# Softmax probabilities scaled in place and transposed, instead of multiplied by a diagonal, in a fused two-block kernel

### Which function is being tuned?

```python
# first block: window of 384 keys + 256 context keys + a sink, per block of 128 queries
logits = jnp.concatenate([s_win, s_ctx, sink_logits(sink, s_win.shape[:-1])], axis=-1)
p = jax.nn.softmax(logits, axis=-1)
o = einsum(p_win, v_i) + einsum(p_ctx, v_ctx)

# second block: compressed (31 keys), selected and window branch, each its own softmax
p_c = masked_softmax(einsum(qb, kc) * scale, m_c);   o_c = einsum(p_c, vc)
p_s = masked_softmax(einsum(qb, ksb) * scale, m_s);  o_s = einsum(p_s, vsb)
p_w = masked_softmax(einsum(qb, kwb) * scale, m_w);  o_w = einsum(p_w, vwb)
o = gb[..., 0:1] * o_c + gb[..., 1:2] * o_s + gb[..., 2:3] * o_w

# memory: 4 heads, 256 keys
p = jax.nn.softmax(s, axis=-1);  o = einsum(p, v)
```

### Which lines change?

For every job but those of the compressed branch, VectorE multiplies each head's probabilities in place by that head's inverse sum, one instruction a head, and TensorE turns each block with a transpose; in the first group of blocks the transpose waits head by head. The compressed branch keeps the product with a diagonal.

```diff
@@ class Job
         self.first = self.last = True
+        self.by_diagonal = False
@@ def dve_scale(e, J)
+            if not J.by_diagonal:
+                for g in range(nh):
+                    p = prs[J.name][:, J.par, g, 0:J.width]
+                    e.tensor_scalar(p, p, rs[:, g:g + 1], None, ALU.mult).then_inc(*VS.up((J.name, "scaled", J.n, g)))
+                return
             eye = ident.unsqueeze(1).broadcast_to([P, nh, P])
             e.tensor_tensor(diagonal(J), eye, rs.unsqueeze(2).broadcast_to([P, nh, P]), ALU.mult).then_inc(
                 *VS.up((J.name, "diagonal", J.n)))
@@ def pe_turn(e, J, banks=(4, 5, 7))
-            e.wait_ge(*VS[J.name, "diagonal", J.n])
+            if J.by_diagonal:
+                e.wait_ge(*VS[J.name, "diagonal", J.n])
...
-                        m = e.matmul(bank[0:w, o:o + P], prs[J.name][:, J.par, g, col:col + w], diagonal(J)[:, g],
-                                     start=True, stop=True, skip_group_check=True)
+                        p = prs[J.name][:, J.par, g, col:col + w]
+                        if J.by_diagonal:
+                            m = e.matmul(bank[0:w, o:o + P], p, diagonal(J)[:, g], start=True, stop=True, skip_group_check=True)
+                        else:
+                            if k == J.k0 and b == 0:
+                                e.wait_ge(*VS[J.name, "scaled", J.n, g])
+                            m = e.transpose(bank[0:w, o:o + P], p, ident)
@@ def nsa_jobs()
+                        J.by_diagonal = br == 0
```

### What does the profiler show before the change?

One profiled execution on the slowest core, in us unless ns is written; L12 is line 12 of the kernel. 1 busy time (PEld: TensorE's weight loads), 2 busy tenths in 40 slices (PEclk: granted clock), 3 DMA queues, 4 the chain that ended last, 5 costly groups with the idle time before them and its releaser, 6 DMA issues.

```text
span 2219.1 us, 26667 instructions
## 1 busy us (share of the span) xinstructions
PE 2160.8 (97%) x11434; PEld 1775.2 (80%) x11434; DVE 1058.5 (48%) x1399; ACT 760.6 (34%) x1150; POOL 85.4 (4%) x81
## 2 busy tenths in 40 slices
PE   6989999999999999999999999999999999999999
PEld 4778788888888888888888888877777677888887
DVE  5768675555437333333443433273375356333322
ACT  4335342222234222223222222323356645222211
POOL 0000000000001000000111000000000002111000
PEclk9999999999999999999999999999999999999999
DMA  9421455555432333233333332323100021333232
GB/s 357 135 84 58 133 171 188 184 187 185 152 105 63 109 95 95 90 100 95 95 95 95 95 99 92 106 90 116 58 1 1 20 76 60 102 103 97 91 100 75
DMA packets 190902, 236.04 MB, mean 106 GB/s; under 512 B 4096, under 2 KB 175392, under 8 KB 190656
## 3 DMA queue, kind: packets, MB, share of 16 engines
q1 hardware_dynamic: 189696, 230.42, 32.2%
q0 software_dynamic: 1088, 3.92, 0.5%
HBM read 231.31 MB, written 2.10 MB: 105 GB/s over the span
## 4 chain that ended last, share of the span: by engine, by line
PE 85%; DVE 6%; ACT 4%; DMA 2%; SPq 1%; issue 1%; DVEq 0%; ACTq 0%
PE ps L417 25%; PE ps L419 24%; PE ps L418 24%; PE ps L693 2%; ACT pr L652 1%; PE ps L623 1%; PE ps L728 1%; DVE wl L355 1%; PE ps L442 1%; SPq L787 1%; ACT wh L343 1%; PE ps L396 1%; PE ps L513 1%; DMA raw<-in_mix_out_w 1%; DVE acc L369 1%
## 5 line engine op out<-in xcount | busy, mean ns | idle before, releaser
L417 PE MATMUL ps<-xh,wh 128*128 128x512 f32 x1672 | 657.3, 393 | 6.9 <-DVE wl L355 3.7
L419 PE MATMUL ps<-xh,wl 128*128 128x512 f32 x1672 | 651.7, 390 | 0.0
L418 PE MATMUL ps<-xl,wh 128*128 128x512 f32 x1672 | 651.4, 390 | 0.0
L355 DVE TENSOR_TENSOR wl<-raw,wh 128x2048 fp32r<-128x2048 f32 (+2 forms) x169 | 376.8, 2229 | 465.6 <-ACT wh L343 465.4
L343 ACT CAST wh<-raw 128x2048 fp32r<-128x2048 f32 (+1 forms) x170 | 314.6, 1851 | 333.6 <-PE ps L419 255.0
L417 PEld LDWEIGHTS ps<-xh,wh 128*128 128x128 f32 x1672 | 313.7, 188 | 77.4 <-DVE wl L355 6.3
L419 PEld LDWEIGHTS ps<-xh,wl 128*128 128x128 f32 x1672 | 313.5, 187 | 66.8
L418 PEld LDWEIGHTS ps<-xl,wh 128*128 128x128 f32 x1672 | 313.7, 188 | 66.3 <-issue 1.4
L418 PE MATMUL ps<-hl,wh 128*128 128x512 f32 x736 | 287.1, 390 | 0.0
L417 PE MATMUL ps<-hh,wh 128*128 128x512 f32 x704 | 274.1, 389 | 0.0
L419 PE MATMUL ps<-hh,wl 128*128 128x512 f32 x704 | 273.9, 389 | 0.0
(11 more groups left out here) (375 smaller groups left out, 1966.8 us busy)
## 6 DMA issues: line engine op xcount, KB each, us to landing
raw<-in_ffn_w SPq DMA_DIRECT2D x52, 1024.0 KB, 5.4
raw<-in_ada_w SPq DMA_DIRECT2D x40, 1024.0 KB, 5.3
raw<-in_ffn_wg SPq DMA_DIRECT2D x22, 1024.0 KB, 5.4
raw<-in_ffn_wu SPq DMA_DIRECT2D x22, 1024.0 KB, 5.3
raw<-in_ffn_w SPq DMA_DIRECT2D x16, 896.0 KB, 4.8
raw<-in_ffn_wd SPq DMA_DIRECT2D x16, 896.0 KB, 5.1
raw<-in_w_in SPq DMA_DIRECT2D x10, 1024.0 KB, 5.2
raw<-in_ffn_wd SPq DMA_DIRECT2D x8, 1024.0 KB, 5.2
```

What stands on the lines that cost most here:

```text
L355: e.tensor_tensor(wl[s][:, 0:n], r[:, 0:n], wh[s][:, 0:n].bitcast(F32), ALU.subtract).then_inc(*WLO.up(i))
L417: e.matmul(dst, ah, bh, start=start, stop=False)
L418: e.matmul(dst, ah, bl, start=False, stop=False)
L419: return e.matmul(dst, al, bh, start=False, stop=stop)
```

### How long did it take before?

| | before |
|---|---|
| time, median of 3 runs (lowest to highest) | 2224.36 us (2220.46 to 2225.35) |
| profiled execution, its span | 2219.1 us |
| TensorE matmul busy | 2160.8 us (97%) |
| VectorE busy | 1058.5 us (48%) |
| ScalarE busy | 760.6 us (34%) |
| chain that ended last, by engine | PE 85%, DVE 6%, ACT 4% |

### What was predicted before the run?

The prediction took TensorE to bound the second attention, with VectorE taking over after the change. Gains of 9 us there, 1 in the first attention and 2 in the memory stage made 12 off 2224: 2212 us, range 2202 to 2223.

### Faster or slower?

The edit hardly moved the run time (+0.34%).

The changed kernel takes 2233.12 us (median of 11 runs, 2230.4 to 2236.41), the kernel before 2224.36 us on the same chip; the ratio is 1.0034, with a 95% interval of 1.0024 to 1.0044. It is slower, by 5 to 10 us.

The account below looks back on a forecast made before the run.

Parts of the forecast that it names:

- The prices: Three softmax stages: turning 0.10 us a block instead of 0.23; scaling a head 0.45 us at 512 columns, 0.25 at 128.
- what sets the end: Second attention: TensorE's before, VectorE takes over after; first attention: VectorE rises, TensorE falls; memory stage: chain of scaling, turning, copy.
- a gain of 9 us: Second attention: four-block steps go from 8.1 to perhaps 6.5 us, steps with one or two blocks win nothing; 9 us counted.
- a gain of 1 us: First attention: VectorE rises from 77.7 to 86 us, TensorE falls from 89.8 to 71; 1 us counted.
- The memory stage: Memory attention, 4 jobs: the chain goes scaling, turning, copy; 2 us gained.
- The sum: Whole kernel: gains in the three stages total 12 us off 2224, so 2212 us.
- The strongest way to slower: First attention and second's low blocks: VectorE sets steps, scalings add 10 to 15 us; about 2232 us; slower 0.08.

### Why was the prediction wrong?

The measured time is 2233 us; 2212 was forecast, with a range from 2202 to 2223.

The prices were right. A transposed block hands over after 0.12 us instead of 0.23 (0.10 was taken), so TensorE lost about 336 x 0.115 = 39 us of work (44 forecast). In-place scaling of a head takes 0.28 us at 128 columns and 0.48 at 512 (0.25 and 0.45 forecast), so VectorE's work grew as forecast: in the first attention two scalings take 0.88 or 1.02 us where the diagonal took 0.43, some 8 us in 16 jobs.

The step that failed is what sets the end. I weighed each stage by the busy sums of its engines: the second attention as TensorE's (96.8 of 100 us), hence a gain of 9 us; the first with VectorE at 77.7 us rising to 86 below a stage of 100, hence a gain of 1 us. The engines' program order makes a loop of the step: maxima on VectorE, exponentials on ScalarE, inverse and scaling on VectorE, and only then the next maxima. Whatever the scaling adds stands in that loop. **The main cause of the loss is the scalings on VectorE: with the scalings alone, and the blocks still turned by products of the old cost, the kernel took 2233.0 us, as long as with the whole change, against 2224.4 before.** With the scalings left out and the transposes kept it took 2207.9 us. That they act through the loop is read from the chain that ended last, not from a run of its own. In steps of the first attention that were VectorE's and ScalarE's before, a step went from 4.89 to 5.35 us, by just what the scalings add. In steps that were TensorE's, at 4.94 us, the loop now takes 5.15, so halving the turning gave nothing there. The stage went from 101.0 to 107.8 us.

The forecast of 9 us for the second attention failed with the same step: it became 4.0 us longer, by one trace each. There the shorter turning is worth something, but only without the scalings: with transposes, and VectorE building its diagonals as before, the kernel took 2217.2 us, and this stage 115.1 us instead of 119.1. With the scalings it takes 123.1. One part of the freed time turned into a new wait: the fourth group of transposes needs the bank of the first, whose copy waits behind the exponentials, which wait for maxima that start after the scalings; these waits for ScalarE's copies sum to 14.0 us over the changed jobs. What this wait alone costs was not tried.

The memory stage, with 2 us forecast, gave nothing: from the start of its first maximum to that of its last it took 12.8 us before and 13.4 after.

The sum also had no term for the clock, and this was the second thing missing. The granted clock of the profiled run fell from 0.995 to 0.982, and what TensorE did after its waits ran in part at half clock. On the chain of the two attentions that is an estimated 24 us in the changed kernel (the length of TensorE's pieces times the share of the clock that they lacked), against 3 before and 8 with the scalings and products of the old cost. So part of what the shorter turning saved seems to have been paid back in clock. It is not what began the loss: with scalings and products the loss was the same, and where that kernel and the one before had the same granted clock of 0.991, it took 2233 us against 2226.4 to 2227.5. What the clock alone costs is open, since no run had the shorter turning at full clock: with every transpose issued twice the half clock on the chain fell to an estimated 10 us and the kernel took 2231.9 us, and with VectorE relieved and TensorE's work halved the first attention still took 102.4 us at a granted clock of 0.90.

The strongest way to slower had been named rightly, with VectorE setting the steps, the scalings on the chain and TensorE idle: 2232 us. It was given too small a chance. It had no half clock in it either, and counted only the low blocks of the second attention, so that its number came so close is in part luck.

### What carries over to other kernels?

In a software pipeline ask for each engine not how busy it is but which loop its instructions close: work that is added between one job's exponentials and the next job's maxima lengthens each step that this loop sets, even where the engine is busy three quarters of the time, as VectorE was here. Before trading work from one engine to another, sum that loop from the timeline, before and after; here it was an estimated 4.6 us (the 5.15 after, less the 0.59 us that two scalings take over a diagonal), so close under TensorE's 4.94 that the scalings took it past. When a producer gets faster, look at its output buffers: here, with three banks for four groups, it waited for the copies. And when TensorE is relieved, look at its granted clock before counting the gain: here it fell from 1.00 to 0.86 in most of the second attention.

### What did the runs show of the hardware?

In the changed kernel the granted clock fell to half while TensorE stood still, and the next work paid. These are slices of 1 us (stretch, length, busy PE, PEld, DVE, ACT, POOL, granted clock):

```profile
167.00:168.00 1.00, 0.08 (x2) 0.00 (x0) 1.00 (x1) 0.00 (x0) 0.00 (x0) 1.00 0.00 0
...
169.00:170.00 1.00, 0.00 (x0) 0.00 (x0) 0.96 (x3) 0.79 (x3) 0.00 (x0) 0.62 0.91 147
...
171.00:172.00 1.00, 0.87 (x8) 0.87 (x10) 0.64 (x3) 0.97 (x5) 0.00 (x0) 0.50 1.02 414
```

TensorE stood from just after 167 us to 171, and the clock went to 0.50, its lower level of 1.2 GHz. The scores of one job that follow take 2.51 us in the chain of waits (1.30 to 1.37 at full clock in the kernel before).

Transposes did not hold the clock down here: with every transpose issued twice the granted clock was 0.93 in the first attention, as with products by the identity. The Trainium skill's page "TensorE: Matmul & The Clock Gate" (section "Part 4: PE-mode transpose") says that the full clock does not engage for transpose mode; in these runs, where the transposes stand between other products, the trace does not show it.
